# A two-layer hybrid decoder: staggering the tiles of a pass, three chunk slots, and a shared place for the output weights

## The diff under test

In an FFN the two tiles run one behind the other. The order of the up matmuls is now by bands (piece u, tile): (0,0), (1,0), (2,0), (0,1), (1,1), then (3,0), (2,1), (4,0), (3,1) and so on to (10,0), (9,1), (10,1). The down matmuls run over all eight blocks for tile 0 and then, in reversed order of blocks, for tile 1; `w_down` has six buffers and ten loads, since two blocks are fetched twice. Norms of tile 0 for the next stage are computed while tile 1 is still in the down matmuls, the pooling's window sums are made per tile, and in the first two passes the pooling matmuls of tile 1 stand inside F1, after two bands. Chunks use three slots, a new one starting at least six steps behind the one before; one buffer (`eGr`) becomes shared by the slots. The output weights are loaded into a place among the chunk slots, behind a wait. Buffers are laid out anew for this.

```diff
+INSERT = 2
 NLEV = {128: 7, 16: 4, 8: 3}
-NA, NCB, NSS = 2, 3, 11
+NA, NCB, NSS = 3, 3, 11
+LEAD = 6
...
-            if slot not in act_a and next_a < n and next_a < next_b + NCB:
+            ahead = [step for j, step in act_a.values() if j == next_a - 1]
+            if slot not in act_a and next_a < n and next_a < next_b + NCB and min(ahead + [LEAD]) >= LEAD:
...
-            self.wo_at = self.aoff
+            self.wo_at = start + 44 * 512
+            assert self.wo_at + 8192 <= NORM_AT and b["C"][1]["at"] >= NORM_END
...
+    def up_bands(self):
+
+        return [(0, 0), (1, 0), (2, 0), (0, 1), (1, 1)] + [(u - ti, ti) for u in range(3, 11) for ti in range(2)] + [(10, 1)]
+
+    def up_items(self):
+
+        return [(2 * u + j, ti) for u, ti in self.up_bands() for j in range(2)]
...
     def pool_out(self, pool, k, st):
-        S, wo = self.S, self.B[k]["O"]["wo"]
+        S, wo, n = self.S, self.B[k]["O"]["wo"], len(self.jobs[k])
+
+        pool.wait_ge(S["cact"], k, "A", n - 1, "-w1")
+        pool.wait_ge(S["cdve"], k, "B", (n - 1) // NCB * NCB, "-t")
...
+                if ti and dc >= 4:
+                    self.dve_ffn_norm(dve, k, st, 0, 0, range(2 * dc - 8, 2 * dc - 6))
...
+        loads = self.down_loads()
+
+        def load_down(q):
+            ti, dc, slot, prev = loads[q]
+            if prev is not None:
+                pool.wait_ge(S["dn"], k, sg, *prev)
+            pool.e.dma_start(out=b["wd"][slot].rearrange("p i d -> p (i d)"), in_=self.w_down[l, dc]).then_inc(*S["ldd%d" % slot].mark(k, sg, ti, dc))
         if st.last:
             self.pool_state_edge(pool, k, sg, b, "fcw%d" % l, NFC)
-        for idx in range(22 * nt):
-            i, t = idx // nt, tiles[idx % nt]
-            if i % 2 == 0 and idx % nt == 0:
-                u = i // 2
+        for idx, (i, ti) in enumerate(self.up_items()):
+            u, t = i // 2, tiles[ti]
+            if i % 2 == 0 and ti == 1 and u >= 1:
+
                 if u + 2 < 11:
-                    if u >= 1:
-                        pool.wait_ge(S["up"], k, sg, (2 * (u - 1) + 1) * nt + nt - 1, 1)
-                        if st.last:
-                            pool.wait_ge(S["so"], k, sg, u - 1)
+                    pool.wait_ge(S["up"], k, sg, self.up_at(2 * u - 1, 1), 1)
+                    if st.last:
+                        pool.wait_ge(S["so"], k, sg, u - 1)
                     self.pool_up(pool, k, l, u + 2)
+                elif u == 9:
+                    for q in range(3):
+                        load_down(q)
                 else:
-                    load_down(u + 2 - 11)
+                    for q in range(3, 6):
+                        load_down(q)
             pool.wait_ge(S["cv"], k, sg, 2 * idx + 1, "end")
             pool.wait_ge(S["silu"], k, sg, idx)
             pool.e.tensor_tensor(out=b["hT"][:, i, t.c0:t.c0 + t.n], in0=b["sa"][idx % 3][:, 0:t.n], in1=b["t0"][(2 * idx + 1) % 6][:, 0:t.n], op=ALU.mult).then_inc(*S["h"].mark(k, sg, idx))
-        for dc in range(2, 8):
-            load_down(dc)
+        for q in range(6, 8):
+            load_down(q)
         if l == 0:
             pool.e.dma_start(out=self.B[k]["M"]["pw"].rearrange("p g c e -> p (g c e)"), in_=self.pool_w).then_inc(*S["pw"].mark(k))
 
+            if st.last:
+                pool.wait_ge(S["so"], k, sg, 10)
+            for dc in range(8):
+                i = pool.e.tensor_copy(out=self.B[k]["M"]["seg", 0][0][:, dc, 0:15], in_=self.HP[:, dc, :])
+            i.then_inc(*S["win"].mark(k, "halo"))
+            pool.wait_ge(S["win"], k, "halo")
+        for q in range(8, 10):
+            load_down(q)
+        if l == 0:
+            self.pool_pool_tile(pool, k, st, 0)
+
+    def down_loads(self):
+
+
+        return [(0, dc, dc % 6, (0, dc - 6) if dc >= 6 else None) for dc in range(8)] + [(1, 1, 1, (1, 7)), (1, 0, 0, (1, 6))]
+
+    def up_at(self, i, ti):
+        return self.up_items().index((i, ti))
...
         pe.wait_ge(S["hal"], k, sg)
-        for i in range(22):
-            u = i // 2
+        for idx, (i, ti) in enumerate(self.up_items()):
+            u, t = i // 2, tiles[ti]
             w = b["w"][u % 3]
-            pe.wait_ge(S["ldw%d" % (u % 3)], k, sg, u)
-            for ti, t in enumerate(tiles):
-                for ab in range(2):
-                    idx = i * nt + ti
-                    pb = self.ring.take(pe, (k, sg, "up", idx, ab), S["cv"], k, sg, 2 * idx + ab, "end")
-                    for kc in range(8):
-                        pe.wait_ge(S["xn"], *self.xkey(k, sg, ti, kc))
-                        ins = pe.e.matmul(pb[:, 0:t.n + 2], lhsT=w[:, ab, kc, (i % 2) * 128:(i % 2 + 1) * 128], rhs=b["xn"][:, kc, t.c0:t.c0 + t.n + 2], start=(kc == 0), stop=(kc == 7))
-                    ins.then_inc(*S["up"].mark(k, sg, idx, ab))
-            if st.last and i % 2 == 1:
+            if idx == 2 * INSERT and l and not st.last:
+                self.pe_pool_tile(pe, k, st, 1)
+            if ti == 0:
+                pe.wait_ge(S["ldw%d" % (u % 3)], k, sg, u)
+            for ab in range(2):
+                pb = self.ring.take(pe, (k, sg, "up", idx, ab), S["cv"], k, sg, 2 * idx + ab, "end")
+                for kc in range(8):
+                    pe.wait_ge(S["xn"], *self.xkey(k, sg, ti, kc))
+                    ins = pe.e.matmul(pb[:, 0:t.n + 2], lhsT=w[:, ab, kc, (i % 2) * 128:(i % 2 + 1) * 128], rhs=b["xn"][:, kc, t.c0:t.c0 + t.n + 2], start=(kc == 0), stop=(kc == 7))
+                ins.then_inc(*S["up"].mark(k, sg, idx, ab))
+            if l and not st.last and idx in (2 * INSERT, 2 * INSERT + 1):
+                for n in range(4):
+                    self.pe_stats(pe, k, st, "F1", 8 + 4 * (idx - 2 * INSERT) + n)
+            if st.last and ti == 1 and i % 2 == 1:
                 pb = self.ring.take(pe, (k, sg, "so", u), S["evA"], k, sg, "so", u)
                 pe.wait_ge(S["xh"], k, sg)
                 for ab in range(2):
                     for kc in range(8):
                         ins = pe.e.matmul(pb[0:34, ab * 256:(ab + 1) * 256], lhsT=b["xg"][:, kc, :], rhs=w[:, ab, kc, :], start=(kc == 0), stop=(kc == 7))
                 ins.then_inc(*S["so"].mark(k, sg, u))
-        for dc in range(8):
-            pe.wait_ge(S["ldd%d" % (dc % 3)], k, sg, dc)
-            for ti, t in enumerate(tiles):
-                pb = self.ring.take(pe, (k, sg, "dn", ti, dc), S["x"], k, sg, ti, dc)
-                for i in range(22):
-                    pe.wait_ge(S["h"], k, sg, i * nt + ti)
-                    ins = pe.e.matmul(pb[:, 0:t.n], lhsT=b["wd"][dc % 3][:, i, :], rhs=b["hT"][:, i, t.c0:t.c0 + t.n], start=(i == 0), stop=(i == 21))
-                ins.then_inc(*S["dn"].mark(k, sg, ti, dc))
-                self.pe_stats(pe, k, st, nxt, nt * dc + ti - 1)
-        self.pe_stats(pe, k, st, nxt, 8 * nt - 1)
+        where = {(ti, dc): (tl, slot) for tl, dc, slot, _ in self.down_loads() for ti in range(tl, 2)}
+        for n, (ti, dc) in enumerate(self.norm_order(st, nxt)):
+            t, (tl, slot) = tiles[ti], where[ti, dc]
+            pe.wait_ge(S["ldd%d" % slot], k, sg, tl, dc)
+            pb = self.ring.take(pe, (k, sg, "dn", ti, dc), S["x"], k, sg, ti, dc)
+            for i in range(22):
+                pe.wait_ge(S["h"], k, sg, self.up_at(i, ti))
+                ins = pe.e.matmul(pb[:, 0:t.n], lhsT=b["wd"][slot][:, i, :], rhs=b["hT"][:, i, t.c0:t.c0 + t.n], start=(i == 0), stop=(i == 21))
+            ins.then_inc(*S["dn"].mark(k, sg, ti, dc))
+            self.pe_stats(pe, k, st, nxt, n - 1)
+        self.pe_stats(pe, k, st, nxt, 15)
...
+            if l and not st.last:
+
+                if 1 <= idx <= 3:
+                    for dc in ((0, 1), (2, 3, 4), (5, 6, 7))[idx - 1]:
+                        self.dve_pooled(dve, k, st, 1, dc)
+                if idx == 2 * INSERT:
+                    self.dve_pool_add(dve, k, st, 1)
+                    S["x"].table[k, "M", "end"] = S["x"].n
+                if idx == 6:
+                    self.dve_ffn_norm(dve, k, st, l, 1, range(8))
+                    self.dve_halo(dve, k, st, sg, b)
+            elif 1 <= idx <= 4:
+                self.dve_ffn_norm(dve, k, st, l, 1, range(2 * idx - 2, 2 * idx))
+                if idx == 4:
+                    self.dve_halo(dve, k, st, sg, b)
...
+            if 10 <= n < 14:
+                blocks = range(2 * n - 20, 2 * n - 18)
+                if l:
+                    self.dve_final_norm(dve, k, st, 0, blocks)
+                else:
+                    self.dve_pool_norm(dve, k, st, 0, blocks)
+            elif n >= 14 and l == 0:
+                for q in range(3 * n - 42, 3 * n - 39):
+                    self.dve_pooled(dve, k, st, 0, q)
...
+    def pool_pool_tile(self, pool, k, st, ti):
+
+        S, b = self.S, self.B[k]["M"]
+        a, m = self.windows(st, ti, 0)
+        hn, (s1, s2) = b["seg", 0][0], b["seg", 0][1][ti]
         for dc in range(8):
```

(146 more changed lines are left out.)

274 lines of the change are left out of this document (149 added, 125 removed).

## The program it belongs to

```python
def conv_ffn(h, prev, w_up, conv_w, conv_b, w_down):
    u = jnp.einsum('bld,df->blf', h, w_up)
    uc, buf = causal_dwconv(prev, u, conv_w)
    uc = uc + conv_b.astype(uc.dtype)
    a, b = uc[..., :D_FF], uc[..., D_FF:]
    return jnp.einsum('blf,fd->bld', jax.nn.silu(a) * b, w_down), buf

# trunk, for each layer i
    h = rmsnorm(x, norm_mix[i])
    if i % N_MIXERS == 0:
        m, c, S = gdn_mixer(h, ...)     # projection, conv, delta rule in chunks, w_out
    else:
        m, pbuf = pool_mixer(h, ...)    # window sums 2/4/8/16, per-group matmul
    x = x + m.astype(x.dtype)
    h = rmsnorm(x, norm_ffn[i])
    f, fbuf = conv_ffn(h, ...)
    x = x + f.astype(x.dtype)
y = rmsnorm(x, norm_final)
```

## Where the time went without the edit

| | before |
|---|---|
| median of 3 runs | 2506.29 us (2472.39 to 2609.34) |
| time of the profiled execution | 2495.23 us |
| span of its slowest core (core 0) | 2493.7 us |
| spans of all cores | 2445.6 to 2493.7 us |
| mean granted TensorE clock, cores | 0.859 to 0.875 |
| PE (matmul) busy | 1929.0 us (77%) |
| DVE / ACT / POOL busy | 1516.8 / 1133.7 / 810.1 us |
| chain that ended last, PE share | 65% |

### Profiler output for the unedited kernel

One profiled execution on the slowest core, in us unless ns is written; L12 is line 12 of the kernel. 1 busy time (PEld: TensorE's weight loads), 2 busy tenths in 40 slices (PEclk: granted clock), 3 DMA queues, 4 the chain that ended last, 5 costly groups with the idle time before them and its releaser, 6 DMA issues.

```text
span 2493.7 us, 44050 instructions; the slowest of 8 cores (2445.6 to 2493.7 us)
## 1 busy us (share of the span) xinstructions
PE 1929.0 (77%) x14445; PEld 1271.7 (51%) x14445; DVE 1516.8 (61%) x2998; ACT 1133.7 (45%) x2164; POOL 810.1 (32%) x825
## 2 busy tenths in 40 slices
PE   5957699939978856699938995975736699818997
PEld 3645556616654545555514554544623366515664
DVE  3857667358727757668448834875733587247852
ACT  3646545316615646556305623555631265105641
POOL 1334313253402245214253410515515233072320
PEclk8968788869988978899969997997865799958998
DMA  5421245536663221245524544321048544513443
GB/s 113 84 53 35 35 81 96 95 52 132 110 109 75 52 70 35 35 81 101 94 48 104 105 89 111 67 62 52 20 80 197 166 86 88 101 26 79 86 88 86
DMA packets 71701, 204.45 MB, mean 82 GB/s; under 512 B 5954, under 2 KB 40914, under 8 KB 58961
## 3 DMA queue, kind: packets, MB, share of 16 engines
q0 software_dynamic: 23856, 141.40, 32.3%
q1 hardware_dynamic: 47624, 60.23, 8.1%
HBM read 321.83 MB, written 21.18 MB: 138 GB/s over the span
## 4 chain that ended last, share of the span: by engine, by line
PE 65%; DVE 9%; DMA 8%; POOL 6%; issue 6%; ACT 5%; SPq 0%; DVEq 0%; ACTq 0%; POOLq 0%
PE pb L1484 27%; PE pb L1499 13%; PE pb L848 8%; POOL arena L1616 4%; PE pb L1040 3%; DVE arena L780 2%; PE pb L1025 2%; PE pb L1389 2%; DMA o_srec<-arena 2%; PE pb L1491 2%; ACT arena L1122 2%; DVE arena L1211 1%; DMA arena<-st_rec 1%; PE pb L771 1%; DMA yp<-arena 1%
## 5 line engine op out<-in xcount | busy, mean ns | idle before, releaser
L1849 DVE SCALAR_TENSOR_TENSOR arena<-pb,vecs_sb,arena 128x384 f32<-128x384 f32 (+1 forms) x1488 | 765.4, 569 | 178.9 <-ACT arena L1528 144.8
L1484 PE MATMUL pb<-arena 128*128 128x386 bf16 (+1 forms) x4224 | 694.7, 327 | 6.1 <-DVE arena L780 4.4
L1484 PEld LDWEIGHTS pb<-arena 128*128 128x128 bf16 x4224 | 417.7, 99 | 278.4 <-issue 26.7
L1528 ACT ACTIVATE arena<-pb,vecs_sb 128x384 f32<-128x384 f32 (+1 forms) x528 | 345.0, 654 | 256.2 <-PE pb L1484 250.7
L1452 POOL TENSOR_TENSOR arena<-arena 128x384 bf16<-128x384 f32 (+1 forms) x264 | 253.2, 959 | 460.7 <-ACT arena L1520 357.1
L1499 PE MATMUL pb<-arena 128*128 128x384 bf16 (+1 forms) x2112 | 344.5, 321 | 0.2 <-DMA arena<-w_down 0.2
L739 ACT ACTIVATE arena<-xT 128x384 bf16<-128x384 f32 (+1 forms) x240 | 118.0, 505 | 473.9 <-DVE xT L1567 290.0
L1122 ACT ACTIVATE arena<-pb 128x512 bf16<-128x512 f32 (+1 forms) x463 | 232.9, 608 | 134.5 <-PE pb L1011 47.4
L1499 PEld LDWEIGHTS pb<-arena 128*128 128x128 bf16 x2112 | 207.8, 98 | 123.1 <-issue 1.0
L848 PE MATMUL pb<-arena 128*128 128x387 bf16 (+3 forms) x1536 | 258.1, 326 | 10.0 <-DVE arena L1849 6.9
L1567 DVE TENSOR_TENSOR xT<-pb,xT 128x384 f32<-128x384 f32 (+1 forms) x96 | 51.7, 538 | 283.6 <-PE pb L1499 283.6
(11 more groups left out here) (190 smaller groups left out, 2110.0 us busy)
## 6 DMA issues: line engine op xcount, KB each, us to landing
arena<-w_up POOLq DMA_DIRECT2D x66, 1024.0 KB, 9.2
arena<-w_down POOLq DMA_DIRECT2D x48, 704.0 KB, 7.2
arena<-w_in POOLq DMA_DIRECT2D x24, 1024.0 KB, 8.7
arena<-scr SPq DMA_DIRECT2D x34, 512.0 KB, 5.6
arena<-st_rec SPq DMA_DIRECT2D x16, 512.0 KB, 6.5
o_srec<-arena SPq DMA_DIRECT2D x16, 512.0 KB, 7.2
arena<-xp SPq DMA_DIRECT2D x14, 512.0 KB
yp<-arena SPq DMA_DIRECT2D x14, 512.0 KB, 3.2
```

The source lines that it names most:

```text
L1484: ins = pe.e.matmul(pb[:, 0:t.n + 2], lhsT=w[:, ab, kc, (i % 2) * 128:(i % 2 + 1) * 128], rhs=b["xn"][:, kc, t.c0:t.c0 + t.n + 2], start=( ...
L1528: act.e.activation(out=b["t0"][c % 6][:, 0:t.n], in_=R.of(k, sg, "up", idx, ab)[:, 2:2 + t.n], func=AF.Identity, bias=self.vcol(fcb, fc), ...
L1849: i = dve.e.scalar_tensor_tensor(out=out[:, off:off + m], in0=pb[:, off + tap:off + tap + m], scalar=w, in1=out[:, off:off + m], op0=ALU.m ...
```

## Expected

The prediction took TensorE to bound the up matmuls, with late w_up loads stopping it. From 2495 us it added 400 for those stops and 50 for down loads, less 175 of gains: 2770 us, range 2640 to 2890.

## Measured

New time over old: 1.1924, so slower.

The change makes the kernel slower: 2948.98 us against 2489.34 us (medians of 4 runs each), a ratio of 1.1924 with a 95% interval of 1.1822 to 1.2026. Ratios here are taken over undisturbed executions, so they need not equal the ratio of two medians over all. The profiled execution of after has a span of 2928.7 us, against 2493.7 us before.

The account below looks back on a forecast made before the run.

Parts of the forecast that it names:

- The direction: Whole kernel: slower, chance 0.85; within 2%, 0.05; faster by over 2%, 0.10.
- the mechanism that was to decide it: Up stages: w_up load issued at 8.8 us of a pair of bands, needed at 9.0, landing 9.2 after issue.
- the price of a late load: Up stages: each of 8 loads in 6 FFNs stops TensorE about 8.3 us, about 400 us in all.
- the gain from the pooling: Pooling, three passes: tile 0's norms and sums hidden, taking back 40, 40 and 20 us.
- more time for the down stages: Down stages: eight down pieces serve one tile each, the queue hardly keeps up; perhaps 8 us an FFN, 50 us.
- The third chunk slot: Chunks: a third slot may save some 15 us a pass, 45 us in all.
- The other edges: Norm edges other than the pooling: a gain of about 30 us.
- The other side that the prediction named: Up stages: loads land in time, gains stand alone, kernel near 2330 us; chance of faster by over 2%, 0.10.

## Review

### Why the prediction was wrong

The direction, and the mechanism that was to decide it, came out as foreseen: GpSimd issues the load of a weight piece behind multiplications that lag TensorE, with one band left before the piece is needed. The main cause of the measured slowdown is that these `w_up` loads come too late, 48 times. TensorE (PE in the profile) waits 374.4 us for them, and its up matmuls, restarted at half the clock, take 101.1 us longer (694.7 to 795.8 us). When only the issue of the loads was moved ahead and all else of the change kept, the ratio to the old kernel fell from 1.1924 to 1.023; when only the issue was moved late in the old kernel, that kernel rose by 21% too. The size was wrong: about 275 us more was forecast from the profiled execution, and 435 us more was measured between the spans. Of the 160 us that were missing, 115 lie in the up stages (from the first up matmul of an FFN to its first down matmul: 400 us forecast, 515.2 measured) and 63 in the pooling; the smaller terms take 18 back.

The step that failed most is the price of a late load. The prediction took about 8.3 us for each, 400 us in all, which is the wait alone; the wait measured 374.4 us. It left out what follows the wait: behind a stop of 8.33 us the granted clock stood at 0.50, the lower level of 1.2 GHz, and the next 64 matmuls took 11.73 us, where 9.15 us were measured with the wait filled by dummy matmuls. Filling 48 waits so took the up matmuls from 795.8 to 694.0 us and the kernel from 2930.30 - 2956.76 to 2849.94 - 2853.02 us. Some of the 102 us is a granted clock of 0.81 that the profiled core of the changed kernel had in the last pass; between cores without it the difference is 86 to 98 us. Wait and restart together come to an estimated 9.8 us a load (374.4 and some 95 us, over 48). The Trainium skill, "TensorE: Matmul & The Clock Gate", section "HAM oscillation — how this bites in real kernels", describes this pattern of tiles separated by waits for DMA, each beginning at the low clock; this trace agrees, with 0.50 in the first 4 us behind the stop and 1.00 from about 6 us on. The old trace could have told as much before: its windows from 524 to 564 us, in the pooling gap of pass 0 where TensorE is mostly idle, show a clock of 0.50, and that from 568 to 572 us, with TensorE at work again since 561 us, 1.00.

The up stages lost 515.2 us in all. Beyond the waits for `w_up` and the longer matmuls, 39.7 us stay. The profile shows two differences that make up most of them: 24.9 us of waiting for the norm of VectorE, against 4.4 us before, and new waits ahead of the first down matmul, 14.3 us in four FFNs (8.8 us of them for `w_down`).

The second failed step is the gain from the pooling. The prediction took back 40, 40 and 20 us by hiding tile 0's norms and window sums under the down matmuls of tile 1. Measured are 37.1 us for all three, by pass 14, 16 and 7. The pooling matmuls of tile 1 that now stand inside F1 are one part of this: in pass 0 that piece takes 16.4 us, of which TensorE is busy 3.97. And the sums of tile 0 are not hidden: the timeline of GpSimd and VectorE at the edge in pass 0, where the down matmuls end at 570.4 us, shows it (start, us, engine, line, operation [idle before]).

```profile
558.76 3.67 POOL L1720 TENSOR_TENSOR arena<-arena 128x342 f32<-128x342 f32 x4 [1.55 <-DVE arena L1782]
568.86 12.82 POOL L1720 TENSOR_TENSOR arena<-arena 128x342 f32<-128x342 f32 x14 [6.44 <-DVE arena L1810]
...
581.79 0.50 DVE L1802 SCALAR_TENSOR_TENSOR arena<-arena 128x328 bf16<-128x328 f32 x1 [1.73 <-POOL arena L1720]
...
582.79 6.84 DVE L1782 SCALAR_TENSOR_TENSOR arena<-xT,vecs_sb,arena 128x328 f32<-128x328 f32 x8
589.55 1.95 DVE L1817 SCALAR_TENSOR_TENSOR xT<-pb,vecs_sb,xT 128x328 f32<-128x328 f32 x4
```

GpSimd stops for 6.44 us with 6 of its 20 window sums of tile 0 made. It goes on only when VectorE has read the first pooled tiles, which free the sum buffers, and VectorE's program puts that reading behind the second to last residual add of the down stage. The sums then end at 581.68 us, 11.3 us after the last down matmul, and the norm of tile 1 (6.84 us) stands ahead of the residual adds of tile 0. The prediction took the sums to be hidden and did not follow the order in VectorE's program that lets GpSimd go on. How much of the missing 63 us this order costs is not shown: no run changed it alone.

The smaller terms: more time for the down stages was forecast at 50 us and measured at 19.3 (or some 34 with the waits ahead of the first down matmul, which are counted above in the up stages). The third chunk slot was put at 45 us, and the chunks became 48.4 us shorter; no run changed the slots alone. The other edges were put at 30 us, against 14.0 for all the rest of the span.

The other side that the prediction named, loads that land in time after all and a kernel of about 2330 us, did not come true, and the gains alone would not have given that time: with the loads issued earlier and most waits gone the kernel still took 2528.71 us. There the six up stages still cost 97.4 us more than in the old kernel, 47.4 us of them waits for `w_up`, and the down stages 26.7 us, which uses up the 90 us that pooling, chunks and other edges give. Whether more weight buffers or another place of the norms would remove that residue was not tried.

### What to carry to other kernels

When an order of work is changed so that a buffer is reused sooner, follow each load from the instruction that issues it: what stands ahead of it in that engine's program, when that is done, and how long before the need it leaves. Here the bytes of `w_up` and its three buffers stayed the same; the new order left a load less time, and moving the issue by a few places in one engine's program took 14% off the changed kernel's time (1.1924 to 1.023 of the old one's). Price a stop of TensorE as the wait and the restart at the lower clock behind it.

### What the runs showed of the hardware that was not expected

A stop of some 8.3 us that comes back every 20 us costs TensorE about 2.6 us more in the next 64 matmuls (11.73 against 9.15 us), and useless matmuls in the stop, 397.3 us of them over the run, pay for themselves: the kernel became 77 to 107 us faster.

`w_down` loads issued in two groups of three land one behind the other. In F0 of pass 0 the first of the six landed 8.8 us after its issue and the last 25.7 us after, and two issued alone at the end of the stage took 6.5 and 6.9 us. Over all stages the median went from 7.2 us, when they were issued one by one, to 14.3 us, while the six down stages became only 19.3 us longer.

A busy TensorE can also be granted less than its full clock: in one up stage of the old kernel, busy 120.57 of 121.70 us, the clock stood at 0.81, between the two levels, on core 0 (0.80 on core 1), while cores 2 to 7 ran the same stage at 1.00 in 101.8 to 101.9 us. No run here shows what lowers it.
